# The order of the query tile pairs in the prompt's main attention: smallest, largest, second, third in place of ascending

## The diff under test

The units of each job keep their pairs, but the pairs run in the order (0, 1), (6, 7), (2, 3), (4, 5). The column of a unit in the small tiles of maxima and sums follows from its tile index, not from its place in the order, and the reciprocal of the sums is taken after the unit that is now last.

```diff
-    units = [(i, j, t) for i in range(NH) for j in range(NJ) for t in range(NT)]
+    order = [t + half for t in (0, 6, 2, 4) for half in range(2)]
+    units = [(i, j, t) for i in range(NH) for j in range(NJ) for t in order]
...
+    def column(s):
+        i, j, t = units[s]
+        return ((i * NJ + j) * NT + t) % NK
...
-                    act.activation(sc[e % 3][:, 0:n], sc[e % 3][:, 0:n], ACT.Exp, bias=nm[:, e % NK:e % NK + 1], scale=-1.0,
-                                   accum_out=sm[:, e % NK:e % NK + 1]).then_inc(s_e, 1)
+                    act.activation(sc[e % 3][:, 0:n], sc[e % 3][:, 0:n], ACT.Exp, bias=nm[:, column(e):column(e) + 1], scale=-1.0,
+                                   accum_out=sm[:, column(e):column(e) + 1]).then_inc(s_e, 1)
...
-                                         op0=ALU.add, op1=ALU.min, accum_out=nm[:, s % NK:s % NK + 1]).then_inc(s_m, 1)
+                                         op0=ALU.add, op1=ALU.min, accum_out=nm[:, column(s):column(s) + 1]).then_inc(s_m, 1)
...
-                if t == NT - 1:
+                if t == order[-1]:
...
-                    ins = dve.reciprocal(cj, sm[:, (s + 1 - NT) % NK:(s + 1 - NT) % NK + NT])
+                    ins = dve.reciprocal(cj, sm[:, column(s) - t:column(s) - t + NT])
```

## The program it belongs to

```python
def fox_attend(q, q_cum, q_pos, k, v, k_cum, k_pos):
    s = jnp.einsum('bqhd,bkhd->bhqk', q, k).astype(jnp.float32) * SCALE
    s = s + (q_cum.transpose(0, 2, 1)[:, :, :, None] - k_cum.transpose(0, 2, 1)[:, :, None, :])
    p = masked_softmax(s, k_pos[None, :] <= q_pos[:, None])
    return jnp.einsum('bhqk,bkhd->bqhd', p.astype(v.dtype), v)
...
    # nsa_attend: the selected branch and the window branch
    s_s = jnp.einsum('bqghd,bgqsd->bghqs', q, kg).astype(jnp.float32) * SCALE + bias_s
    p_s = masked_softmax(s_s, (ok & (dist_s >= 0))[:, :, None])
...
    mask_w = (dist_w >= 0) & (dist_w < WINDOW) & (kw_pos[None, :] >= 0)
    s_w = s_w + rb[rel_bucket(dist_w)].transpose(2, 3, 0, 1)
    p_w = masked_softmax(s_w, mask_w)
```

## The kernel as it stood

| | before |
|---|---|
| time, median of 3 runs | 2075.52 us (2073.93 to 2078.88) |
| the profiled execution's own time | 2079.37 us |
| its span | 2077.6 us |
| mean granted TensorE clock | 0.952 |
| TensorE busy | 1869.2 us (90%) |
| VectorE busy | 1011.2 us (49%) |
| ScalarE busy | 735.0 us (35%) |
| GpSimd busy | 543.1 us (26%) |
| first and last start of an attention exponential (L2238) | 749.5 and 1148.0 us |

### Profiler output for the unedited kernel

The page is one execution under the profiler, slowest core; times in us unless marked ns, Lnnn a source line. Parts: engine busy times, 40 slices in busy tenths (PEclk is TensorE's granted clock), DMA queues, the critical chain, the costliest instruction groups (busy, mean ns, idle before and its releaser), DMA issues. The chain is left out here.

```text
span 2077.6 us, 31665 instructions
## 1 busy us (share of the span) xinstructions
PE 1869.2 (90%) x11624; PEld 1633.9 (79%) x11624; DVE 1011.2 (49%) x1899; ACT 735.0 (35%) x1456; POOL 543.1 (26%) x626
## 2 busy tenths in 40 slices
PE   2998999998867889988989798999999999799995
PEld 2887877997644777777777586999999999776674
DVE  2323521333333557777777653323332333366997
ACT  2233411212212157777777532111211211133352
POOL 4310022422362422222211201111221122143452
PEclk9899999999988579999999899999999999999998
DMA  6453353356996943332211122111111111064533
GB/s 146 89 116 110 121 164 120 108 187 201 312 248 215 226 132 69 68 66 62 62 47 62 64 82 74 40 49 40 45 56 40 40 50 61 18 227 142 184 137 133
DMA packets 168966, 229.21 MB, mean 110 GB/s; under 512 B 44717, under 2 KB 113126, under 8 KB 168712
## 3 DMA queue, kind: packets, MB, share of 16 engines
q1 hardware_dynamic: 144282, 154.58, 24.8%
q0 software_dynamic: 24560, 73.03, 12.8%
HBM read 192.59 MB, written 40.18 MB: 112 GB/s over the span
## 5 line engine op out<-in xcount | busy, mean ns | idle before, releaser
L121 PE MATMUL gate_acc<-o_T_hi,w_gate_split_hi 128*128 128x352 f32 x528 | 171.1, 324 | 2.3 <-ACTq L2696 2.3
L2322 DVE TENSOR_TENSOR pa_probs_T_lo<-pa_t,pa_probs_T_hi 128x512 fp32r<-128x512 f32 (+3 forms) x288 | 148.1, 533 | 49.7 <-ACT pa_probs_T_hi L2253 45.4
L121 PE MATMUL up_acc<-o_T_hi,w_up_split_hi 128*128 128x352 f32 x528 | 171.0, 324 | 0.7 <-DVEq L2739 0.7
L122 PE MATMUL up_acc<-o_T_lo,w_up_split_hi 128*128 128x352 f32 x528 | 169.9, 322 | 0.0
L122 PE MATMUL gate_acc<-o_T_lo,w_gate_split_hi 128*128 128x352 f32 x528 | 169.9, 322 | 0.0
L123 PE MATMUL up_acc<-o_T_hi,w_up_split_lo 128*128 128x352 f32 x528 | 169.8, 322 | 0.0
L123 PE MATMUL gate_acc<-o_T_hi,w_gate_split_lo 128*128 128x352 f32 x528 | 169.6, 321 | 0.0
L2253 ACT ACTIVATE pa_probs_T_hi<-pa_t 128x512 fp32r<-128x512 f32 (+3 forms) x288 | 132.3, 473 | 80.2 <-PE pa_t L2177 74.3
L2177 PE MATMUL pa_t<-ident,pa_scores 128*128 128x128 f32 x816 | 138.4, 275 | 19.2 <-DVE pa_probs_T_lo L2322 18.2
L2238 ACT ACTIVATE pa_scores<-pa_scores,pa_neg_max 128x128 f32<-128x128 f32 (+1 forms) x192 | 143.5, 747 | 27.3 <-DVE pa_neg_max L2276 23.6
L121 PE MATMUL y_acc<-w_down_split_hi,act_split_hi 128*128 128x512 f32 x308 | 125.1, 406 | 20.0 <-DVE act_split_lo L3061 19.2
(11 more groups left out here) (441 smaller groups left out, 4776.2 us busy)
## 6 DMA issues: line engine op xcount, KB each, us to landing
w_down_raw<-in_w_down SPq DMA_DIRECT2D x59, 512.0 KB, 4.5
fox_k_pages<-in_cache_fox_kv SPq DMA_DIRECT2D x64, 256.0 KB, 7.1
w_rows<-in_cache_fox_kv POOLq DMA_DIRECT2D x48, 256.0 KB, 8.5
w_gate<-in_w_gu SPq DMA_DIRECT2D x22, 512.0 KB, 3.8
w_up<-in_w_gu SPq DMA_DIRECT2D x22, 512.0 KB, 3.7
w_rows<-in_w_in SPq DMA_DIRECT2D x5, 2048.0 KB, 9.3
sel_pages<-in_cache_nsa_kv POOLq DMA_DIRECT2D x64, 128.0 KB, 7.9
pa_k_fox<-scratch_kf_d POOLq DMA_DIRECT2D x32, 256.0 KB, 6.3
```

What stands on the lines that cost most here:

```text
L121: pe.matmul(out, a[0][at], b[0][bt], start=start, stop=False)
L122: pe.matmul(out, a[0][at], b[1][bt], start=False, stop=False)
L2322: dve.tensor_tensor(lo, PT[n % 2][:, 0:m * P].rearrange("p (m n) -> p m n", n=P), hi, ALU.subtract).then_inc(s_cd, 1)
```

## Forecast, written ahead of the run

TensorE's work plus its waits for VectorE in the main attention was taken to set the time. Forgetting and selected jobs add 13 us, window jobs 3, relief returns 4: net +12 us, 2088 us, range 2070 to 2106 us (8 in 10).

## On the chip

Run time went up by 0.85%.

The changed kernel is slower: 2094.66 us (median of 4 runs, 2093.01 to 2095.26) against 2077.2 us of the kernel before on the same chip; the ratio is 1.0085 with an interval of 1.0066 to 1.0104. That is 17.5 us. The profiled execution took 2095.26 us, its span is 2093.5 us.

The account below looks back on a forecast made before the run.

Parts of the forecast that it names:

- TensorE's work and its waits set the time, and only the waits can change: Main attention: TensorE busy 360.68 of 402 us, plus waits of 21.9 and 17.8 us; products, copies and exponentials stay unaltered.
- 0.96 us of filler leave the step of the largest transposes: Largest pair's transposes: they meet four value products instead of 12, so 8 x 0.12 us of TensorE work leaves.
- 0.4 us of products and an exponential of 0.62 us: Same step: about 0.4 us of additional score products (an estimate), and one exponential growing from 0.39 to 0.62 us.
- That step then waits about 0.8 us more: Step of the largest transposes: it lacks 0.96 - 0.4 + 0.23, about 0.8 us more per job.
- The forgetting and selected jobs were put at 13 us: Main attention: about 0.8 us more in each of 16 forgetting and selected jobs, 13 us in all.
- 4 us of relief in the step of the largest scores: Old largest step: largest scores now meet the smallest transposes, not the second-largest, so about 4 us of waiting comes back.
- The window jobs were put at 3 us: Eight window jobs, with at most ten tiles per pair: perhaps 3 us more.
- the main term: Step of the largest transposes: about 0.8 us more per job, 13 us over 16 forgetting and selected jobs.
- The rival, that light steps around the heavy one let ScalarE and VectorE get ahead (2066 us): Main attention: a quarter of 39.7 us of waits disappears, 2066 us; chance of faster by over 0.2%: 0.20.

## Review

### Why the kernel is slower, and where the prediction was right and where it failed

The prediction was 2088 us, 12 us more, in a range of 2070 to 2106 us; measured were 2094.66 us, 17.5 us more.

**The cause.** In this stage TensorE works in program order beside ScalarE and VectorE, which copy the transposed probabilities out of two buffers. One step of its program holds the scores of one pair, the transposes of the pair ahead of it and the value products of the pair ahead of that. Beside the largest pair's transposes (15 tiles in four chunks) and in the step behind them TensorE waits for these copies, and value products of an earlier pair put between the chunks are nearly free. The ascending order put 12 products there, the changed one puts 4; the second pair's step, which had 4 products and hardly a wait, now has 16. Two runs show it from both sides. With 8 of the 12 products left out in the old order, 23 us of TensorE work less, the time fell only from 2077.73 to 2073.92 us, which is not clear of the spread, and the waits for copied chunks rose from 17.8 to 36.8 us. With the 4 products issued three times in the changed order, 23 us of work more, it rose only from 2094.66 to 2098.31 us, and these waits fell from 11.2 to 0.9 us. With the same tripling in both orders their difference is 9.2 us in place of 17.5 (the stage's, 6.3 in place of 15.5): the missing filler is about half of what the change costs. This share is a rough one, as the tripling also shortened a wait in the old order.

**TensorE's work and its waits set the time, and only the waits can change: right.** The instructions and the clock are the same, nearly the whole difference lies in the main attention, and the idle time of TensorE's weight loads rose by 13.3 us of the stage's 15.5 us.

**0.96 us of filler leave the step of the largest transposes: right in kind and size,** by the two runs above. Two details of that step were misread. The scores that the largest transposes meet after the change are the second pair's (7 tiles), not the third's; the numbers used, 0.4 us of products and an exponential of 0.62 us, are the second pair's. And both exponentials of the pair grow, not one: from 0.39 to 0.62 us and from 0.50 to 0.73 us.

**That step then waits about 0.8 us more: this is the step of the prediction that failed.** The wait inside it didn't grow. It was 1.47 us in a selected job before and after, and it fell by 0.15 us in a forgetting and by 0.66 us in a window job. In a selected job the step fell from 4.86 to 4.47 us, as much as its work without the waits. The loss appears one step later. The smallest pair's products used to stand beside the second pair's transposes in a step with 0.20 us of wait; that step now holds the largest pair's 16 products, with 1.32 us of wait. It waits 1.05 to 1.12 us more in each of the 24 jobs, about 26 us; the steps of the smallest and of the largest transposes give back about 6.5 us each. Summed over a job, waits rose by 0.57 us in the forgetting, 0.90 us in the selected and 0.15 us in the window jobs; eight of each make 13 us. The two steps have to be read together: with the products tripled in the changed order the waits shrank in both steps, and the two steps together grew by 0.12 us for 0.96 us of work.

**The terms.** The forgetting and selected jobs were put at 13 us, less 4 us of relief in the step of the largest scores, so 9 us; by these sums they gave 8 x (0.57 + 0.90) = 11.8 us. The window jobs were put at 3 us and gave 8 x 0.15 = 1.2 us. The relief itself was 1.3 us: the step of the largest scores waited 0.91 us before and 0.93 us after in a selected job, 1.04 and 0.86 us in a forgetting one. So from the second job on, the predicted 12 us and the measured ones nearly meet (about 12.5 us by the jobs' lengths, from 50.45 to 52.16 us for a round of three jobs). In part that is luck, as the main term stood on a step that waited no longer, and the wait came in another.

**What the sum left out is the first job.** The time from its first scores to the next job's rose from 11.99 to 15.84 us. Of these 3.9 us, 1.4 are work that only comes earlier (4 tiles of transposes at 0.11 and 8 products at 0.12 us); about as much comes back at the end, where the last job got 1.5 us shorter. The other 2.5 us are waits (2.6 before, 5.1 after). The largest of them is in the step of the largest transposes, 2.27 us, where the later selected jobs have 1.47 us. The largest pair now comes when there is almost nothing ahead of it to put between its chunks; that this is why was not tried.

**The rival, that light steps around the heavy one let ScalarE and VectorE get ahead (2066 us), fell.** The time rose. In the old order the smallest transposes met the second pair's scores, a light step, and the next one ran with 0.20 us of wait. But this isn't needed: the order smallest, third, largest, second (3, 11, 15, 7 tiles) has no such light step and is as fast as before (2076.49 us beside 2078.61 us).

**What stays open** is the other part, 6.3 us of the stage's 15.5 us, which is there with the products tripled in both orders. In the traces the first job gives 3.2 us (12.61 against 15.84 us), the 22 jobs behind it some 4.5 us (0.56 us in most rounds of three, 51.88 against 52.44 us), and the end takes 2.0 us back. The waits that TensorE's list still shows there in the changed order are nearly all value products waiting for VectorE's output reduction: 23.0 us, against 14.2 us in the old order with the same tripling. But the old order also waits 18.1 us for copied chunks and the changed one 0.9 us, so the visible waits together are longer in the faster of the two and don't explain the difference. That the wait for the reduction is the cause wasn't tried; a run with the reduction earlier in VectorE's order would have to show it. The order smallest, largest, third, second (3, 15, 11, 7 tiles) has as few products beside the largest transposes and costs only 8.5 us. That is near the filler's share by the tripled runs (17.5 - 9.2 = 8.3 us), so the other half would lie in what follows the largest pair; no run shows this directly.

### What to carry to other kernels

In a software pipeline in which several stages of different units share one step, reordering units of unequal size changes which stage fills which wait. Pair the stage that waits on other engines for its buffers with much independent work of the engine that sets the time. Here the two orders that put the unit with the most such waits right behind the smallest one were the slow ones. A wait can appear one step behind the place where its filler was lost, so sum over both. A row of busy time doesn't say whether an instruction is paid: leave some of them out, or issue them twice, in one place, and see whether the time moves.

### What the runs showed that was not expected

- A TensorE product has no single price in this stage. Eight of 0.12 us a job, 23 us in all, cost 3.6 us beside the largest transposes in the changed order and 11.9 us beside the second pair's in the old one (2.2 and 10.5 us where each time is first compared with the kernel before that was timed beside it). In the latter the next step's wait for VectorE's output reduction fell from 0.54 to 0.06 us. Leaving out eight beside the largest transposes in the old order gave back 3.8 us, which is not clear of the spread.
- TensorE's busy time rose by 10.3 us in the stage with the same instructions, since records of 0.28 us that start 0.12 us apart hide waits of up to 0.16 us each. The weight loads' busy time rose by 2.1 us.
- The Trainium skill, Perfetto Trace Analysis, section "Optimization Strategy", says that where the most-contended engine changes over time, interleaving those regimes may improve a kernel. Here the order of large and small pairs was changed in four ways. Two were slower (2094.66 and 2086.26 us) and two made no measurable difference (2075.0 and 2076.49 us); none was faster, and by these runs it depends on which work meets which wait. That the limiting engine changes from pair to pair was not shown.
